# A two-layer diffusion backbone: the attention stages without walls between engines, their projections placed inside the attention loops

### What is the reference?

```python
for l in range(DEPTH):                       # DEPTH = 2
    x = x + 0.5 * gate * swiglu(modulate(rms_norm(x)))              # also for ctx
    px, pc = (split_proj(modulate(rms_norm(t)) @ w_in[l]) for t in (x, ctx))
    # differential attention, 4 heads: two softmaxes of 64 features each
    q, k = axial_rope(px[0]), axial_rope(px[1])                     # latent tokens only
    od = (softmax(q1 @ k1) - lam * softmax(q2 @ k2)) @ v            # keys: context and latent
    yd = rms_norm(od) * (1 - lam_init)
    # latent attention, 8 heads: ranks 384 (q) and 256 (k, v)
    qn, qr = rms_norm(px[3]) @ w_uq ;  kn, v = rms_norm(px[4]) @ w_ukv ;  kr = axial_rope(px[5])
    ym = softmax(qn @ kn + qr @ kr) @ v
    yf = real(fft2(px[6]))                                          # 4 groups of 128 features
    x = x + gate * (sum_b(sigmoid(px[7][b]) * (y_b @ W_b)) @ w_out) # also for ctx in layer 0
    x = x + 0.5 * gate * swiglu(modulate(rms_norm(x)))
```

### What does the change do?

All seven walls of a layer are taken out; single semaphores stand where one engine needs another's data. The order of the weight units changes, and TensorE's work is placed anew:

- the second pair of q and k units runs with the rotations between them; the first v half follows the first scores;
- the other v halves and the latent projections (`FILLS`) go into the differential loop, one after every second item in layer 0, after every item in layer 1;
- the Fourier projections and the latent value projections go between the norm steps of both mixers (`between`), so that the two norms overlap;
- each latent head has one weight unit of its own (`uk`: its q and k columns), projected once per head in the latent loop;
- ScalarE copies all projection results out of PSUM; VectorE did; the squares move to ScalarE and their sums to GpSimd, low parts of the latent norm from GpSimd to VectorE;
- x is stored to a DRAM tensor of 2 MB once it is final for these stages, its SBUF space holds q, k and other temporaries, and it is loaded back during the merge;
- the maxima of an item's two score tiles become one reduction over both banks;
- weight units are split at their own width, not at the widest of a loop's units;
- the conditioning matmuls ahead of some norms go between the norm's steps.

The diff, cut:

```diff
-        def phase_wall(eng, me, walls):
-            eng.drain().then_inc(phase_end[me], 1)
-            walls[0] += 1
-            for other in phase_end:
-                if other != me:
-                    eng.wait_ge(phase_end[other], walls[0])
...
+FILLS = ["v0.1", "v1.0", "v1.1", "L0.0", "L0.1", "L1.0", "L1.1", "L2.0", "L2.1"]
+FILL_EVERY = [2, 1]
+        def fill_at(l, t):
+            n, off = divmod(t, FILL_EVERY[l])
+            return FILLS[n] if t >= 0 and off == 0 and n < len(FILLS) else None
...
 # SyncE
+                load_units(att(l, A_Q23), [("proj", W)] * 2)
+                sp.wait_ge(psum_free, FREE + M[("pre", l, 1)]["q"])
+                sp.dma_start(saved, x[:]).then_inc(x_saved, 16)
...
+                load_units(M[("merge", l)]["u"], [("merge", (1024, 512))] * 6)
+                sp.wait_ge(ymlo_ready, 4 * (l + 1))
+                sp.wait_ge(ab_done, fourier_jobs(l))
+                sp.dma_start(x[:], saved).then_inc(x_back, 16)
...
 # TensorE
+                piece(l, "q23.0")
+                rotate(l, 0)
+                rotate(l, 1)
+                piece(l, "q23.1")
+                rotate(l, 2)
+                rotate(l, 3)
+                piece(l, "k23.0")
+                rotate(l, 4)
+                rotate(l, 5)
+                piece(l, "k23.1")
                 diff_attention(l)
-                phase_wall(pe, "pe", walls)
...
+                between(l)
                 mla_attention(l)
-                phase_wall(pe, "pe", walls)
                 fourier(l)
-                phase_wall(pe, "pe", walls)
...
                 scores(0)
+                piece(l, "v0.0")
+                rotate(l, 6)
+                rotate(l, 7)
                 for t in range(len(items) + 3):
                     if t + 1 < len(items):
                         scores(t + 1)
...
+                    if fill_at(l, t) is not None:
+                        piece(l, fill_at(l, t))
...
+            def between(l):
+                pe.wait_ge(cacc_ready, 3 * (l + 1))
+                means([(accKV, both, KV_RANK), (accQ, cols, Q_RANK)], B_LST)
+                piece(l, "F0.0")
+                pe.wait_ge(rstd_ready, done["norm"])
+                row(B_KV, 0, both)
+                row(B_Q, TOK // P, cols)
+                piece(l, "F0.1")
+                pe.wait_ge(osq_ready, DIFF_HEADS * (l + 1))
+                means([(Osq[:, h, :], cols, 2 * DIFF_HD) for h in range(DIFF_HEADS)], B_DST)
+                piece(l, "F1.0")
+                pe.wait_ge(rstd_ready, done["norm"])
+                row(B_TR, 0, cols)
+                row(B_O, nt, cols)
+                piece(l, "F1.1")
+                pe.wait_ge(ylo_ready, FREE_NX + done["chunk"] + KVC)
+                piece(l, "kvv0.0")
...
 # the latent loop
-                    if t < len(items):
-                        for i, p in mla_extras(l, t)[1]:
-                            mla_half(l, i, p)
+                    if mla_fill(l, t) is not None:
+                        mla_head(l, mla_fill(l, t))
...
 # ScalarE
+            def take(l, name, dst, cols, bank):
+                used(att(l, {"q01": 0, "k01": 1, "q23": A_Q23, "k23": A_K23, "F0": A_F, "F1": A_F + 1}[kind]), int(h))
+                nc.scalar.copy(dst, ps[:, bank, cols]).then_inc(evacuated, 1)
...
 # VectorE
-                for m, bank in enumerate(banks):
-                    ins = nc.vector.reduce_max(mx[:, a % 2, m:m + 1], ps[:, bank, 0:nk], AX_X)
-                link(ins)
+                src = ps[:, banks[0], 0:nk] if n == 1 else ps[:, banks[0]:banks[0] + 2, 0:nk]
+                link(nc.vector.reduce_max(mx[:, a % 2, 0:n], src, AX_X))
```

More of the change, by code:

```diff
@@ L76, in mark, with add @@
         marks[name] = dict(c, **k)
-    def add(kind, n, w):
+    def add(kind, n, w, counted=1):
         for _ in range(n):
@@ L105, in unit_plan @@
         mark(("pre", l, 1))
[L106 to L118, removed]
+        for kind, n, w in (("proj", 8, (1024, 1024)), ("kr", 1, (1024, 1024)), ("proj", 2, (1024, 1024)),
+                           ("kvv", 2, (256, 256)), ("uk", MLA_HEADS, (QC * P, KVC * P))):
+            add(kind, n, w, 0)
         mark(("merge", l))
@@ new lines, in build @@
+        T = {k: X[:, a:a + 512] for k, a in T.items()}
+        CQ = v(X[:, 0:2560], "p (c n) -> p c n", c=5)
+        accQ, accKV, sq_tmp = X[:, 2560:3072], X[:, 3072:3584], X[:, 3584:4096]
+        kr = X[0:MLA_QD, 3584:4096]
+        YM = v(X[:, 0:2048], "p (c n) -> p c n", c=4)
+        DFT_D = X[:, 2048:2304]
+        Pm = v(X[:, 2560:3584], "p (b n) -> p b n", b=2)
+        Vt = v(SA, "p (t n) -> p t n", t=4)
+        Pd = v(SB, "p (b m n) -> p b m n", b=2, m=2)
+        Ff = v(SB, "p (g n) -> p g n", g=4)
@@ L356, in item_list, with mla_fill @@
             return items, pairs
[L358 to L368, removed]
+        def mla_fill(l, t):
+            per = len(item_list(l, 1)[0])
+            h, off = divmod(t + 1, per)
+            return h + 1 if t >= 0 and off == 0 and h + 1 < MLA_HEADS else None
         @block.sync
@@ L445, in _ @@
         def _(pe):
-            walls, done = [0], dict(norm=0, group=0, chunk=0, item=0, pair=0, rot=0, part=0, head=0,
-                                    four=0)
+            done = dict(norm=0, group=0, chunk=0, item=0, pair=0, head=0, four=0)
             def half(u, h, i=0, per=0):
@@ L503, in norm, with row, x_norm @@
                 ins.then_inc(stat_done, 1)
[L504 to L522, removed]
+            def row(bank, k, cols):
+                pe.wait_ge(rb_used, FREE + done["group"] - 1)
+                for n, t in enumerate(range(cols.start, cols.stop, P)):
+                    ins = nc.tensor.matmul(ps[:, bank, t:t + P], rs[:, k + n:k + n + 1].to_broadcast([P, P]),
+                                           ident[:], start=True, stop=True)
+                done["group"] += 1
+                ins.then_inc(rb_ready, 1)
+            def x_norm(d, cols, a=None):
                 tiles = range(cols.start, cols.stop, P)
@@ new lines, in mla_head @@
+            def mla_head(l, i):
+                u, b = att(l, A_UK + i), 4 * (i % 2)
+                if i >= 2:
+                    pe.wait_ge(q_ready, done["head"] + i - 1)
+                elif i == 1:
+                    pe.wait_ge(rb_used, FREE + done["group"] - DIFF_HEADS)
+                for h, cols, k, hi, lo in ((0, width(l < DEPTH - 1), QC, CNh, CNl), (1, slice(0, TOK), KVC, CKh, CKl)):
+                    if i == 0:
+                        pe.wait_ge(evacuated, evac(l, f"kvv1.{h}"))
+                    half(u, h)
+                    feature_tile(u, h, ps[:, b + h, cols], 0, k, True, True, hi, lo, cols).then_inc(half_used, 1)
@@ L706, in mla_attention @@
                 a0, g0 = done["item"], done["pair"]
-                for p in range(4):
-                    mla_half(l, 0, p)
+                mla_head(l, 0)
+                mla_head(l, 1)
+                pe.wait_ge(rb_used, FREE + done["group"])
                 def scores(t):
                     h, g, _, col, nk = items[t]
-                    MKh, MKl = MK[h % 2]
+                    b = h % 2
                     if t == 0 or items[t - 1][0] != h:
@@ L739, in fourier @@
             def fourier(l):
-                m = M[("four", l)]
                 both = l < DEPTH - 1
-                for j in range(2):
-                    proj(m["u"] + j, m["q"] + j, width(both))
-                pe.wait_ge(psum_free, FREE + m["q"] + 2)
-                pe.wait_ge(tables_loaded, 16 * (2 * l + 2))
+                pe.wait_ge(o_ready, done["pair"])
+                pe.wait_ge(tables_loaded, 32 * (l + 1))
                 jobs = [(g, cols) for g in range(FG) for cols, _ in streams(both)]
@@ L795, in _ @@
-                for j in range(2):
-                    proj_tokens(u + 2 + j, q + 2 + j, DC, xnh, xnl, lambda t: rotation(4 * j + t))
-                phase_wall(pe, "pe", walls)
-                diff_attention(l)
-                phase_wall(pe, "pe", walls)
-                pe.wait_ge(part_lo, PARTS * l + 5)
-                norm([(head_squares(h), width(both), 2 * DIFF_HD, 1) for h in range(DIFF_HEADS)])
-                phase_wall(pe, "pe", walls)
-                m = M[("latent", l)]
-                u, q = m["u"], m["q"]
@@ L806, in _ @@
-                proj(u, q, width(both))
-                proj(u + 1, q + 1, width(both), slice(0, TOK))
-                proj(u + 2, q + 2, slice(0, TOK))
-                pe.wait_ge(part_lo, PARTS * l + 6)
-                norm([(SB[:, 0:512], width(both), Q_RANK, QC), (SB[:, 512:1024], slice(0, TOK), KV_RANK, KVC)])
-                phase_wall(pe, "pe", walls)
-                pe.wait_ge(ylo_ready, FREE_NX + done["chunk"])
-                m = M[("mla", l)]
-                for j in range(2):
-                    proj_tokens(m["u"] + j, m["q"] + j, KVC, CKh, CKl)
+                if ("pre", l, 1) in ADA_AT:
+                    pe.wait_ge(mods_ready, ADA_AT[("pre", l, 1)] + 1)
@@ L820, in _ @@
```

(173 more changed lines are left out.)

665 lines of the change are left out of this document (310 added, 355 removed).

### What does the profiler show before the change?

The page is one execution under the profiler, slowest core; times in us unless marked ns, Lnnn a source line. Parts: engine busy times, 40 slices in busy tenths (PEclk is TensorE's granted clock), DMA queues, the critical chain, the costliest instruction groups (busy, mean ns, idle before and its releaser), DMA issues.

```text
span 2577.3 us, 29577 instructions
## 1 busy us (share of the span) xinstructions
PE 2347.2 (91%) x12136; PEld 1931.3 (75%) x12136; DVE 1104.7 (43%) x1874; ACT 840.7 (33%) x1353; POOL 87.2 (3%) x86
## 2 busy tenths in 40 slices
PE   5999999867787999999999999999998577898998
PEld 3778777756654788777787777788878465798998
DVE  3323324464455233463232353233354546356554
ACT  4322223232233222342222243222332324345443
POOL 1000001000000000010000010000010000001000
PEclk8999999977778999999999999999999788999999
DMA  6443434200110122144434333433232011354453
GB/s 276 160 171 127 152 140 150 99 21 1 35 43 33 52 98 95 61 146 180 151 127 160 126 139 147 172 131 107 74 139 83 5 35 43 111 183 143 168 193 130
DMA packets 62901, 296.86 MB, mean 115 GB/s; under 512 B 6321, under 2 KB 11953, under 8 KB 39217
## 3 DMA queue, kind: packets, MB, share of 16 engines
q1 hardware_dynamic: 53552, 227.88, 24.9%
q10 hardware_dynamic: 9216, 67.11, 6.8%
HBM read 293.92 MB, written 1.05 MB: 114 GB/s over the span
## 4 chain that ended last, share of the span: by engine, by line
PE 84%; DVE 7%; ACT 3%; issue 2%; DMA 1%; PEld 1%; POOL 0%; DVEq 0%; PEldq 0%; POOLq 0%; SPq 0%; ACTq 0%
PE ps L460 24%; PE ps L461 23%; PE ps L462 23%; PE ps L482 3%; PE ps L656 2%; DVE w_lo L1246 2%; PE ps L648 1%; ACT scratch L995 1%; DVE score_max L1435 1%; PE ps L491 1%; ACT w_hi L877 1%; PE ps L675 1%; PE ps L515 1%; PE ps L627 1%; DMA ada_bias<-in_ada_b 1%
## 5 line engine op out<-in xcount | busy, mean ns | idle before, releaser
L1246 DVE TENSOR_TENSOR w_lo<-w_raw,w_hi 128x1024 fp32r<-128x1024 f32 (+5 forms) x516 | 529.6, 1033 | 887.1 <-ACT w_hi L877 886.1
L877 ACT CAST w_hi<-w_raw 128x1024 fp32r<-128x1024 f32 (+5 forms) x516 | 458.6, 894 | 1335.6 <-PE ps L462 1241.7
L460 PE MATMUL ps<-xn_hi,w_hi 128*128 128x512 f32 (+1 forms) x2208 | 805.4, 365 | 39.4 <-DVE xn_lo L1319 12.6
L461 PE MATMUL ps<-xn_hi,w_lo 128*128 128x512 f32 (+1 forms) x2208 | 796.9, 361 | 0.0
L462 PE MATMUL ps<-xn_lo,w_hi 128*128 128x512 f32 (+1 forms) x2208 | 796.0, 360 | 0.0
L460 PEld LDWEIGHTS ps<-xn_hi,w_hi 128*128 128x128 f32 x2208 | 425.9, 193 | 123.5 <-issue 52.7
L462 PEld LDWEIGHTS ps<-xn_lo,w_hi 128*128 128x128 f32 x2208 | 425.4, 193 | 61.8
L461 PEld LDWEIGHTS ps<-xn_hi,w_lo 128*128 128x128 f32 x2208 | 426.3, 193 | 58.7
L460 PE MATMUL ps<-split_scratch,w_hi 128*128 128x512 f32 (+1 forms) x976 | 353.5, 362 | 1.6 <-DVEq L1514 1.4
L461 PE MATMUL ps<-split_scratch,w_lo 128*128 128x512 f32 (+1 forms) x976 | 350.3, 359 | 0.0
L462 PE MATMUL ps<-split_scratch,w_hi 128*128 128x512 f32 (+1 forms) x976 | 350.3, 359 | 0.0
(11 more groups left out here) (138 smaller groups left out, 1652.8 us busy)
## 6 DMA issues: line engine op xcount, KB each, us to landing
w_raw<-in_up SPq DMA_DIRECT2D x88, 1024.0 KB, 4.8
ada_w<-in_ada ACTq DMA_DIRECT2D x64, 1024.0 KB, 7.1
w_raw<-in_merge SPq DMA_DIRECT2D x48, 768.0 KB, 4.3
w_raw<-in_dn SPq DMA_DIRECT2D x32, 768.0 KB, 4.8
w_raw<-in_dn SPq DMA_DIRECT2D x32, 640.0 KB, 4.3
w_raw<-in_proj SPq DMA_DIRECT2D x20, 1024.0 KB, 4.8
w_raw<-in_wout SPq DMA_DIRECT2D x16, 512.0 KB, 3.6
scratch<-in_ada SPq DMA_DIRECT2D x6, 1024.0 KB, 7.5
```

The lines of the kernel that those rows point to most:

```text
L460: nc.tensor.matmul(out, w_hi, hi, start=first, stop=False)
L461: nc.tensor.matmul(out, w_lo, hi, start=False, stop=False)
L877: nc.scalar.copy(wh[:, u % 2, h, 0:w], raw[:, u % RAW, h, 0:w]).then_inc(hi_ready, 1)
L1246: nc.vector.tensor_tensor(wl[:, u % 2, h, 0:w], raw[:, u % RAW, h, 0:w], wh[:, u % 2, h, 0:w].bitcast(F32), ALU.subtract).then_inc(split_r ...
```

### What were the times without the change?

| | before |
|---|---|
| median of 3 runs | 2584.27 us (2581.41 to 2588.32) |
| profiled execution, its own time | 2579.21 us |
| profiled execution, span | 2577.3 us |
| TensorE matmul busy | 2347.2 us (91%) |
| TensorE weight load busy (overlaps) | 1931.3 us (75%) |
| VectorE busy | 1104.7 us (43%) |
| ScalarE busy | 840.7 us (33%) |
| GpSimd busy | 87.2 us (3%) |
| granted TensorE clock, mean | 0.942 of full speed |
| chain that ended last | TensorE 84%, VectorE 7%, ScalarE 3% |

### What was expected?

TensorE sets the end but is neither full nor at full clock, its differential and latent loops waiting on the softmax chain. Sum: 2584 - 65 (layer 0) - 45 (layer 1) - 7 + 5 = 2472 us, range 2420 to 2530.

### Faster or slower?

Faster: a run takes 6.4% less time than it did.

The median is 2421.36 us (2419.54 to 2424.09, 4 runs) against 2584.43 us for the kernel before (now of 4 runs): a ratio of 0.9363, 95% interval 0.935 to 0.9377.

A forecast was written before the change was run, and what follows sets the result against it.

The forecast's parts named there:

- the term for layer 1: Attention stages of layer 1: about 45 us gained, taken by the same shares as layer 0's gain.
- Layer 0's 65 us: Attention stages of layer 0: about 65 us gained over differential loop, norms, latent loop and first wall.
- 30 us to the differential loop: Layer 0: filled loop of about 90 us, against 70 plus about 50 for the same projections outside it.
- 25 to the norms: Layer 0's 85 us window of norms and latent projections loses its walls and overlaps Fourier projections: 25 us gained.
- 5 to the latent loop: Layer 0's latent loop keeps its chain, with a gain of 5 us.
- 5 to the first wall: Removal of layer 0's first wall, counted without its own figure within the about 65 us.
- 24 x 0.404 us: Time of one projection half of 24 matmuls, less at full clock; nine fills in layer 0's loop: some 50 us.
- about 30 at full clock: TensorE's own 40 us in layer 0's differential loop would be about 30 us at full clock.
- The weight splits inside the loop: Splits in the differential loop add VectorE time, 0.814 us each.
- The store and load of x: Storing x and loading it back should hide, at a few us in the merge.
- The few us for the conditioning matmuls inside the norms: Conditioning matmuls placed inside the norms: a few us gained.
- The way to the other side: Each of 72 attention items waits for a fill, growing 2 us (144 us): about 2610 us; chance of slower 0.06.

### Why was the prediction wrong in size and right in direction?

The main cause of the measured 163 us is that TensorE no longer stands idle between the stages of the attention part: its idle time fell by 99.0 us, and, as it was kept busy, as many matmuls as before (12136) took 60.6 us less at a mean granted clock of 0.975 instead of 0.942. No single piece carries it. With the projections taken out of the differential loops again the kernel took 2462.14 us, 40.8 more than the changed kernel's 2421.36; with twelve walls put back 2448.74, 27.4 more; with the Fourier projections ahead of the norm steps 2436.27, 14.9 more; with all three 2498.99, 77.6 more. Running the two norms one after the other on top, with one more wall a layer, cost another 15.9 us, and making the queries' parts inside the loop and holding the second q and k pair for the first pair's copies another 23.7. That brings back 117.3 us.

**The step that failed is the term for layer 1, "by the same shares about 45 us".** It measured 76.7 us (452.1 to 375.4 from the norm ahead of the mixers to the norm after the merge), almost as much as layer 0 with 80.9. The forecast took layer 1 for a smaller layer 0, and its two attention loops have 8 and 16 items against 16 and 32. But most of what the change removes does not go with items: both layers have the same walls, the same two norms, the same v and half of the latent projections at full width, and a first wait of about the same length at the loop's start (8.2 and 7.8 us on the query parts). The three edits together (walls, projections out of the loop, Fourier projections first) cost 37.3 us in layer 0 and 42.5 in layer 1. Up to the Fourier transform TensorE had been idle 95.6 us in layer 0 and 76.5 in layer 1, which is not half. Of these it lost 49.7 and 48.1, and its busy time fell by 27.6 and 28.3 us: in layer 1 the idle time alone gave what the whole term had (48.1 against 45), and the shorter busy time came on top.

**Layer 0's 65 us were nearer to the measured 80.9, but in part by luck.** The forecast gave 30 us to the differential loop, 25 to the norms, 5 to the latent loop and, by what is left of the 65, 5 to the first wall. Taking the projections out of the loop brought back 17 us in layer 0, not 30. The stretch from the norm ahead of the mixers to the first scores, of which only the wall was counted, went from 95.5 to 54.8 us; the four halves of the v projections left it, and as one of them runs for 5.9 us in the loop (518.11 to 524.03 us), an estimate of the rest is 17 us. The differential loop with its projections was put at about 90 us and took 101.0, of which TensorE was busy 90.31. The latent loop was said to keep its chain, and it did: first to last scores take 118.1 us before and 116.4 after. The forecast's cost of a projection half (24 matmuls of 512 columns), "24 x 0.404 us", or 9.7, adds up durations that overlap: the starts lie 0.23 us apart, and a half takes about 5.5. Its sum of some 50 us for nine halves does not follow from the 9.7, and came out right.

**The clock was named in one stage and counted nowhere else.** The forecast wrote that TensorE's 40 us in the differential loop would be "about 30 at full clock", but its loop of about 90 us is 40 and 50, and no term names the clock of another stage. From the norm ahead of the mixers to the Fourier transform the granted clock rose from 0.83 to 0.92 in layer 0 and from 0.84 to 0.96 in layer 1. With the projections outside the loop it fell back there from 0.97 and 1.00 to 0.84 and 0.83, so the projections pay twice: by the idle time that they fill and by the clock. The levels behind these means are 1.2 and 2.4 GHz; the engine ran dense projections where the mean is near 1 and waited for exponentials where it is low. The Trainium skill ("TensorE: Matmul & The Clock Gate", section "Loop structure matters more than you think") says that the loop nest decides whether matmuls stay at the full rate; these traces agree, with 0.97 for the filled loop of layer 0 and 0.84 for the bare one.

**The smaller terms.** The weight splits inside the loop were named as added VectorE time; VectorE has 55.96 of 101 us there and no wait of TensorE on a split shows among the large ones. The store and load of x, put at a few us, cost nothing that shows: from the Fourier transform to the norm after the merge the time is 268.6 against 272.2 us, and 149.7 against 150.0. The few us for the conditioning matmuls inside the norms are not isolated; outside the two layers' stretches the whole kernel changed by about 2 us.

**The way to the other side came half true.** It had every one of the 72 items of the attention loops grow by 2 us because projections stand between scores and transposes. The differential loop did grow, by 32.3 us over 16 items in layer 0, 2.0 us each, and by 26.2 over 8 in layer 1. That growth is the projections' own time, which left the stages before and behind, and the 48 latent items, which got only their heads' units as before, did not grow.

**VectorE's relief was no cause in the two parts that were run.** With the q and k copies on VectorE and two maxima per item again the kernel took 2419.29 us, the same. The Trainium skill ("VectorE: DVE Perf Modes", section "Specifications") places ScalarE nearer to PSUM; these traces agree, with 687 ns for a copy of 128x512 on VectorE and 582 ns on ScalarE. But which engine made the eight copies of a layer did not move the end.

**What stays open.** Some 46 of the 163 us were not brought back by any run. With everything named above put back, the stretch up to the first norm matmul behind the differential loop was as long as before (164.1 against 164.2 us in layer 0, 134.4 against 133.8 in layer 1); the stretch from there to the Fourier transform was still 22.0 and 16.5 us shorter. There the traces show two waits of TensorE that the kernel before has and that kernel has not, or has shorter: for the sums of squares of the latent norm, which VectorE made one after the other, and the drain behind them (10.9 us), and for the parts of the latent heads (22.1 us, now 10.2). That these make up a part of the rest is argued from the waits, not shown. Nor was it run what taking out the walls alone would do to the kernel before.

### What carries over to other kernels?

When a stage is bound by a softmax chain, size the gain of filling it by TensorE's idle time and clock in that stretch, not by the number of items; fixed steps (barriers, norms, first waits) cost a short layer here about as much as a long one. Look for independent matmul work that lies next to the waits, and for operands that can be ready one stage earlier; barriers put back into the filled kernel cost about 2.3 us each here. Moving copies between engines that are not awaited bought nothing here.

### What did the runs show of the hardware that was not expected?

A wall of four engines cost only 2.3 us on average (27.4 us for twelve put back), with 3.0 us as TensorE's longest single wait on another engine's drain there; in the kernel before the longest wait at a wall was 6.4 us, on GpSimd's drain. A store of 2 MB from SBUF to DRAM and its load back, beside the weight stream, are issued in 0.43 and 0.36 us, and the medians to landing are 13.1 and 8.9 us (two of each); no wait of TensorE in the trace names either. One maximum over two PSUM banks took 950 ns against 549 ns for each of two, means over the loop's mixed widths, so that joining them saves 0.15 us.
